# Summing the last two partial rows of squares on VectorE, and spreading the first batch's cached-key products over two weight tiles, in a two-layer hybrid decoder step

**Trace summary.** One profiled execution on the slowest core, in us unless ns is written; L12 is line 12 of the kernel. 1 busy time (PEld: TensorE's weight loads), 2 busy tenths in 40 slices (PEclk: granted clock), 3 DMA queues, 4 the chain that ended last, 5 costly groups with the idle time before them and its releaser, 6 DMA issues.

```text
span 1378.6 us, 28540 instructions
## 1 busy us (share of the span) xinstructions
PE 1330.4 (97%) x11640; PEld 1256.8 (91%) x11640; DVE 803.7 (58%) x998; ACT 449.4 (33%) x596; POOL 582.8 (42%) x256
## 2 busy tenths in 40 slices
PE   7999999999999999999999998989999999999994
PEld 7999999999999999999999963469999999999994
DVE  3256774777655553332958999848687555540045
ACT  3331234443333332212523244434433333221123
POOL 2342432355566654443323340014365555664361
PEclk9999999999999999999999999999999999999998
DMA  6222241323333333222599989942223333332201
GB/s 248 62 80 75 65 106 50 82 78 105 84 95 92 91 114 106 84 81 74 203 353 310 330 284 375 347 169 85 83 87 91 91 91 91 87 115 88 101 22 62
DMA packets 84428, 180.46 MB, mean 131 GB/s; under 512 B 25977, under 2 KB 26106, under 8 KB 83842
## 3 DMA queue, kind: packets, MB, share of 16 engines
q1 hardware_dynamic: 83666, 175.50, 39.2%
q0 software_dynamic: 688, 3.92, 0.9%
HBM read 173.33 MB, written 6.05 MB: 130 GB/s over the span
## 4 chain that ended last, share of the span: by engine, by line
PE 88%; DVE 9%; ACT 2%; issue 1%; DMA 0%; SPq 0%; ACTq 0%; DVEq 0%
PE ps L1070 77%; DVE pj L2304 2%; PE ps L1460 2%; PE ps L1577 1%; PE ps L1218 1%; PE ps L1564 1%; DVE tiny L2381 1%; PE ps L1553 1%; PE ps L1539 0%; DMA raw<-in_w_ab_in 0%; PE ps L1535 0%; PE ps L1322 0%; DVE hid_t L1870 0%; PE ps L1357 0%; DVE x L1835 0%
## 5 line engine op out<-in xcount | busy, mean ns | idle before, releaser
L906 POOL TENSOR_TENSOR wl<-raw,wh 128x1024 fp32r<-128x1024 f32 (+1 forms) x179 | 492.8, 2753 | 610.7 <-ACT wh L435 610.7
L1070 PE MATMUL ps<-xh,wh 128*128 128x260 f32 x2112 | 435.8, 288 | 16.1 <-DVE xl L1842 9.2
L1070 PE MATMUL ps<-xl,wh 128*128 128x260 f32 x2112 | 429.9, 285 | 0.0
L1070 PE MATMUL ps<-xh,wl 128*128 128x260 f32 x2112 | 429.6, 285 | 0.0
L435 ACT ACTIVATE wh<-raw 128x1024 fp32r<-128x1024 f32 (+1 forms) x179 | 199.9, 1117 | 538.2 <-PE ps L1070 537.7
L1070 PEld LDWEIGHTS ps<-xh,wh 128*128 128x128 f32 x2112 | 331.2, 191 | 23.2 <-issue 17.9
L1070 PEld LDWEIGHTS ps<-xl,wh 128*128 128x128 f32 x2112 | 330.7, 190 | 0.0
L1070 PEld LDWEIGHTS ps<-xh,wl 128*128 128x128 f32 x2112 | 330.0, 190 | 0.0
L1070 PE MATMUL ps<-hh,wh 128*128 128x260 f32 x704 | 142.1, 283 | 0.0
L1070 PE MATMUL ps<-hh,wl 128*128 128x260 f32 x704 | 141.5, 282 | 0.0
L1070 PE MATMUL ps<-hl,wh 128*128 128x260 f32 x704 | 141.3, 282 | 0.0
(11 more groups left out here) (352 smaller groups left out, 1491.7 us busy)
## 6 DMA issues: line engine op xcount, KB each, us to landing
raw<-in_w_f_in SPq DMA_DIRECT2D x88, 512.0 KB, 3.6
pages<-in_cache_kt SPq DMA_DIRECT2D x128, 256.0 KB, 4.2
pages<-in_cache_v SPq DMA_DIRECT2D x128, 256.0 KB, 4.3
raw<-in_w_f_out SPq DMA_DIRECT2D x32, 704.0 KB, 4.1
raw<-in_w_ab_in SPq DMA_DIRECT2D x23, 512.0 KB, 3.6
raw<-in_w_cd_in SPq DMA_DIRECT2D x20, 512.0 KB, 5.5
raw<-in_w_ab_out SPq DMA_DIRECT2D x8, 512.0 KB, 3.6
raw<-in_w_cd_out SPq DMA_DIRECT2D x8, 512.0 KB, 6.4
```

The lines of the kernel that those rows point to most:

```text
L906: nc.gpsimd.tensor_tensor(wl[:, j % SPLIT, 0:b * P], raw[:, j, 0:b * P], wh[:, j % SPLIT, 0:b * P].bitcast(F32), ALU.subtract).then_inc(w_ ...
L1070: mm = nc.tensor.matmul(out[h], w[:, slot, block_at * P:block_at * P + P], rows[k][:, HT * h:end if h else HT], start=start and a, stop=st ...
```

**Starting point.**

- median of 3 runs: 1380.81 us (1380.47 to 1381.0)
- the profiled execution's own time: 1380.47 us
- its span, first to last instruction: 1378.6 us
- mean granted TensorE clock: 0.990 of full speed
- busy: PE, PEld, DVE, ACT, POOL: 97%, 91%, 58%, 33%, 42% of the span
- chain that ended last: PE 88%, DVE 9%, ACT 2%, issue 1%

**Reference program.**

```python
def _layernorm(x, g, b):
    xf = x.astype(F32)
    mu = jnp.mean(xf, axis=-1, keepdims=True)
    var = jnp.mean(jnp.square(xf - mu), axis=-1, keepdims=True)
    return ((xf - mu) * lax.rsqrt(var + EPS) * g + b).astype(x.dtype)
...
def _fox_logits(q, k, cq, ck, qi, ki):
    s = jnp.einsum('bqhd,bkhd->bhqk', q, k, preferred_element_type=F32) * (FOX_HD ** -0.5)
    s = s + cq[..., :, None] - ck[..., None, :]
    return jnp.where(ki[None, :] <= qi[:, None], s, -jnp.inf)
...
def _trunk(x, conv_a, gla_s, past, conv_d, ab_p, cd_p, ffn_w_in, ffn_w_out, ln_g, ln_b):
    for layer in range(DEPTH):
        if layer % 2 == 0:
            m, conv_a, gla_s = _mixer_ab(x, conv_a, gla_s, ab_p)
        else:
            m, k_rows, v_rows, lf_rows, conv_d = _mixer_cd(x, past, conv_d, cd_p)
        x = _layernorm(DN_ALPHA * x + m, ln_g[layer, 0], ln_b[layer, 0])
        x = _layernorm(DN_ALPHA * x + _ffn(x, ffn_w_in[layer], ffn_w_out[layer]), ln_g[layer, 1], ln_b[layer, 1])
    return x, conv_a, gla_s, k_rows, v_rows, lf_rows, conv_d
```

**Change tried.**

`add_squares` goes one step further: VectorE adds the last two partial rows into one, and `square_sums` then needs two matmuls in the program instead of four. In `key_slots` batch 0 is no longer left out behind the first tile of group 1 and done whole (four page slots) behind the second; its first two slots now go behind tile (1, 0), its last two behind tile (1, 1), as with the other batches. The waits for `ln_std` and for `q_staged` of batch 0 move with them to (1, 0).

```diff
@@ -1180,9 +1180,8 @@
             def square_sums(idx):
 
                 pe.wait_ge(ln_sq_added, LN_OF[idx] + 1)
-                for r in range(2):
-                    for h in range(2):
-                        mm = nc.tensor.matmul(ps[:, 4 + h, 0:HT], ones, sq[:, r, HT * h:HT * h + HT], start=r == 0, stop=r == 1)
+                for h in range(2):
+                    mm = nc.tensor.matmul(ps[:, 4 + h, 0:HT], ones, sq[:, 0, HT * h:HT * h + HT], start=True, stop=True)
                 mm.then_inc(ln_var, 1)
 
             def sums(idx):
@@ -1441,9 +1440,7 @@
             def key_slots(i, j):
 
                 two, b = j // 2, 2 * i + j // 2 - 2
-                if (i, j) == (1, 0):
-                    return
-                if j % 2 == 0 or b == 0:
+                if j % 2 == 0:
                     if b == 0:
                         pe.wait_ge(ln_std, 2)
                     else:
@@ -1453,7 +1450,8 @@
                             turn_scores(0)
                     pe.wait_ge(q_staged, b + 1)
                 first, last = b % 4 == 0, b % 4 == 3
-                for s in range(4) if b == 0 else (2 * (j % 2), 2 * (j % 2) + 1):
+                for h in range(2):
+                    s = 2 * (j % 2) + h
                     pe.wait_ge(page_in[s], 64 * b + 64)
                     for pair in range(4):
                         for g in range(4):
@@ -1790,7 +1788,8 @@
 
                 dve.wait_ge(ln_sq, LN_BASE[idx] + KD)
                 link(V.tensor_tensor(sq[:, 0:4, :], sq[:, 0:4, :], sq[:, 4:8, :], ALU.add))
-                V.tensor_tensor(sq[:, 0:2, :], sq[:, 0:2, :], sq[:, 2:4, :], ALU.add).then_inc(ln_sq_added, 1)
+                link(V.tensor_tensor(sq[:, 0:2, :], sq[:, 0:2, :], sq[:, 2:4, :], ALU.add))
+                V.tensor_tensor(sq[:, 0, :], sq[:, 0, :], sq[:, 1, :], ALU.add).then_inc(ln_sq_added, 1)
 
             def inverse_deviation(idx):
 
```

**Outcome.** Run time went up by 0.53%.

| | before | changed |
|---|---|---|
| median | 1380.53 us (8 runs) | 1388.8 us (8 runs, 1382.02 to 1392.58) |
| changed / before, 95% interval | | 1.0053 [1.0037, 1.007] |
| span of the profiled execution | 1378.6 us | 1388.0 us |
| mean granted TensorE clock in it | 0.990 | 0.986 |

The changed kernel is slower, by 8.3 us in the medians (the two medians alone give a ratio of 1.0060). Its executions spread wider than those of the kernel before, of which 24 lie between 1377.5 and 1384.05 us: 45 of the changed kernel, taken with their clocks, run from 1382.02 us at a mean granted clock of 0.991 to 1392.58 us at 0.986.

The account below looks back on a forecast made before the run. The prediction took TensorE to bound the kernel at all changed places. A loss of 3.7 us in the combined input projection plus 1.3 us in two feed-forward norms made 5.0 us, less a little slack: 1385.3 us, range 1381.8 to 1387.3.

Parts of the forecast that it names:

- its direction: Whole kernel: chances 0.75 slower, 0.2 within 0.2%, 0.05 faster.
- The added add waits for GpSimd: Norms of both feed-forward products: VectorE's add waits for GpSimd's subtraction; TensorE waits 1.6 us, saves 0.96, loses 0.65 us each.
- The reason given: At the norms: an SBUF-only VectorE operation seems to wait for GpSimd's to end; a 64-element copy lasts 1.48 us.
- The delay of VectorE: Combined input projection: add ends at 669.25, next tile takes 1.0, so the 64-element copy ends about 1.8 us later.
- The wait moved to TensorE: Combined input projection: TensorE stands behind tile (1, 0) until queries are placed, 682.85 instead of 679.13, costing 3.7 us.
- The sum left TensorE's clock out: All changed places: TensorE's savings less its new waits, 3.7 + 1.3 = 5.0 us lost, with no clock term.
- a little for slack in the attention stage: Attention stage behind the combined input projection: slack there takes a little off the 5.0 us sum; no size given.

**Why the prediction was wrong, though its direction and its waits held.**

The forecast was 1385.3 us, between 1381.8 and 1387.3; the changed kernel took 1388.8 us against 1380.53, a ratio of 1.0053 [1.0037, 1.007]. The main cause of the loss is TensorE's new idle wait for the queries behind tile (1, 0), the first weight tile of group 1 of the combined input projection: 3.40 us in the profile, and after it the engine worked at 1.2 GHz, so that 64 key matmuls took 3.46 us instead of 1.96. Up to the end of batch 0's key products that stage alone lost 5.1 us of the 9.4 between the two profiled spans. The late add of squares has 1.4 us of these 5.1, and it costs about 0.7 us more at each of the other two norms. By the whole times the two halves of the change weigh about the same: with only the square sums changed the kernel took 1384.43 us, with only the key products moved 1383.87.

**The added add waits for GpSimd: right, and shown.** The prediction let the 0.65 us add of 520 elements last until GpSimd's subtraction was over, and TensorE wait 1.6 us, less 0.96 us saved: 0.65 us lost at each feed-forward norm. The add took 2.86 us, and the first of these norms lost 0.7 us. Both terms were too large, and by luck their errors cancel: TensorE waited 1.29 us, and its square-sum matmuls took 1.15 us instead of 1.92, 0.8 less. With the last add reading one operand from PSUM it took 0.70 us in the middle of GpSimd's operation. With only the square sums changed the kernel took 1384.43 us; with the PSUM form of them 1378.08 us. The reason given, that an operation of VectorE on SBUF alone waits, was too wide: a `TENSOR_SCALAR` of 128x1, in SBUF alone, took 0.15 us beside the same GpSimd operation. In the Trainium skill, the page "SBUF — State Buffer", section "SBUF: two separate sides", says that a VectorE operation with two SBUF inputs and a GpSimd operation that reads SBUF exclude each other for a whole instruction, the one that starts first having the right of way. The traces agree: 2.86 us with two SBUF inputs, 0.70 us with one.

**The delay of VectorE: right in kind, 0.4 us too long.** The prediction noticed that a copy of 64 elements already waited there, and so took VectorE to be 1.8 us late and not 2.9. The copy shrank from 1.48 to 0.13 us. The queries were placed 2.24 us later in the trace (copies into `q_wide` ending at 683.41 against 681.17, where the prediction took 681.05), 0.86 us of which had arisen ahead of this norm: about 1.4 us of new delay.

**The wait moved to TensorE: right.** The prediction put a 3.7 us loss on having the queries awaited at (1, 0) instead of under tile (1, 1). The stage lost 5.1 us, 1.5 us of it the slow key matmuls (3.46 less 1.96), which leaves 3.6. The changed kernel with 27 unused matmuls put into the wait, which kept the key matmuls at full clock, lost 3.6 us in this stage (29.80 us against 26.24). With only the key products moved, the wait was 2.69 us, the stage lost 2.2 us and the kernel took 1383.87 us, ratio 1.0034 [1.0021, 1.0047]. So either half of the change loses by itself; they are close to additive (1.0028 and 1.0034 against 1.0053). With 0.7 us at each of the two feed-forward norms the places of the waits make 5.0 us, the sum that the prediction had.

**The sum left TensorE's clock out: this step failed.** It priced an idle TensorE as the idle time only, and then took off "a little for slack in the attention stage". No such slack showed: the attention stage took 1.5 us longer. With 27 matmuls whose result is not used put into the wait, the key products started no earlier, but took 1.95 us, and the kernel took 1383.95 us, ratio 1.0027 [1.0015, 1.0039]. Working through the wait is thus worth 0.26%, 3.6 us (4.9 us in the medians), with intervals wide enough that 1 or 6 would also do. Of the clock's cost 1.5 us lies at the key products and is shown to come from the wait. In the changed kernel's profile there are further low-clock stretches in the attention stage (a clock of 0.55 at 840 to 842 us against 1.00 before) and behind it, where 1.5 and 1.2 us were lost without a new wait.

The spread of the executions points the same way. Over 45 executions of the changed kernel the time falls by 1.5 us for each 0.001 more of mean granted clock (a straight line through the pairs, correlation -0.94), and that line gives 1383.8 us at a clock of 0.990; a line fitted in the same way through 24 executions of the kernel before gives 1379.8 us there. The mean clock of the executions was 0.989 before, 0.987 in the changed kernel and 0.990 with the wait filled, which was still 3.5 us slower than the kernel before. By these figures 3.5 to 4 us are waits, by the places in the profiles 5.0; the remainder up to the measured 8.3 us goes with the clock. In the Trainium skill, the page "TensorE: Matmul & The Clock Gate", section "What's actually happening", says that the engine falls to 1.2 GHz when idle. The changed kernel's trace agrees, with 0.50 after the 3.40 us wait; behind the 2.69 us wait, with only the key products moved, it stayed at 1.00. The same section of the Trainium skill says that the place of the transitions shifts between runs of the same kernel. No trace here shows two runs of one kernel; the 1382.02 to 1392.58 us of the changed one fit it.

**Open:** why the attention stage of the changed kernel has more low-clock stretches, and whether the wait ahead of it is their cause. TensorE's waits in that stage are the same (6.6 and 6.7 us in sum for one that comes five times). The profiled execution with the wait filled had low-clock stretches there too (0.50 at 836 to 838 us), and its attention stage took 109.5 us, as long as the changed kernel's 109.4 and longer than the 107.9 before. With only the square sums changed the places of the waits account for 2.8 us (0.7, 1.4 and 0.7), and the median lost 4.0; the rest is not located. Nor can the 2.69 us wait that brought no low clock and the 3.40 us wait that did, one profile each, be taken for a border.

**What to carry to other kernels.**

Before an engine takes over a step to save TensorE time, look at what the third engine does at that moment: at the first feed-forward norm the add gained 0.9 us when it read PSUM (397.15 us instead of 398.01 from that norm to the next) and cost 0.7 us when it read only SBUF. A wait that is hidden under a tile should stay behind the tile; moving it ahead costs the idle time and may cost the clock behind it. Where a wait on a busy TensorE can't be avoided, price it with the low clock that may follow, and widen the range by the spread that this brings.

**What the runs showed of the hardware that was not expected.**

- Matmuls without use, put into a 3.4 us wait of TensorE, made the kernel faster (1383.95 against 1388.8 us); the 64 matmuls behind the wait then ran at 2.4 GHz (1.95 against 3.46 us).
- The same program spread over 10.6 us (1382.02 to 1392.58), most of it in line with the mean granted clock (0.991 to 0.984, correlation -0.94).
- An operation of VectorE with two inputs in SBUF, started 0.07 us behind one of GpSimd, lasted 2.86 us; with one of the inputs in PSUM it took 0.70 us inside GpSimd's operation.
